# Sparse attention of the samples in steps of four samples: a decoder step on one Trainium2 core

**Profiler page.** The page is one execution under the profiler, slowest core; times in us unless marked ns, Lnnn a source line. Parts: engine busy times, 40 slices in busy tenths (PEclk is TensorE's granted clock), DMA queues, the critical chain, the costliest instruction groups (busy, mean ns, idle before and its releaser), DMA issues.

```text
span 2150.9 us, 31915 instructions
## 1 busy us (share of the span) xinstructions
PE 1977.7 (92%) x13423; PEld 1734.4 (81%) x13423; DVE 1021.7 (48%) x1429; ACT 710.4 (33%) x1179; POOL 255.9 (12%) x231
## 2 busy tenths in 40 slices
PE   5997999898989997999999979898999899999995
PEld 4785764647979567999999979887965799999995
DVE  5994774242374225544432176755522364444213
ACT  2113553233452144322222232754313332222221
POOL 2340001110230003000000121021200210000011
PEclk8996999999999998999999989999999999999998
DMA  6893005554254511222222222243551222222221
GB/s 227 335 374 139 1 1 196 192 175 162 79 166 147 196 40 49 89 88 87 86 85 87 87 63 82 89 153 128 181 186 41 77 69 88 88 88 85 87 86 59
DMA packets 59656, 254.75 MB, mean 118 GB/s; under 512 B 10224, under 2 KB 10624, under 8 KB 45904
## 3 DMA queue, kind: packets, MB, share of 16 engines
q1 hardware_dynamic: 40320, 135.39, 19.6%
q0 software_dynamic: 14656, 109.53, 13.7%
q10 hardware_dynamic: 4576, 8.34, 1.1%
HBM read 244.89 MB, written 12.68 MB: 120 GB/s over the span
## 4 chain that ended last, share of the span: by engine, by line
PE 81%; DVE 12%; ACT 4%; DMA 1%; issue 1%; POOL 0%; SPq 0%; ACTq 0%; DVEq 0%; POOLq 0%
PE ps L1576 77%; DVE work L1102 3%; PE ps L1838 2%; DVE big L1163 1%; PE ps L1744 1%; DVE work_r L1124 1%; DVE rinv L1086 1%; DVE wring_r L1116 1%; ACT whi L677 1%; DVE x L1105 1%; ACT work L848 1%; DVE mc L1537 0%; DMA cst<-in_const 0%; DMA mc<-in_cmpv,idx 0%; ACT big L882 0%
## 5 line engine op out<-in xcount | busy, mean ns | idle before, releaser
L1576 PE MATMUL ps<-work_r,whi 128*128 128x272 f32 x4352 | 761.1, 292 | 46.9 <-ACT work_r L689 27.6
L1576 PEld LDWEIGHTS ps<-work_r,whi 128*128 128x128 f32 x4352 | 632.3, 191 | 60.7 <-issue 39.9
L1576 PE MATMUL ps<-work_r,wring_r 128*128 128x272 f32 x2432 | 511.2, 292 | 0.0
L677 ACT ACTIVATE whi<-wring 128x1024 fp32r<-128x1024 f32 (+1 forms) x232 | 242.3, 1045 | 788.4 <-PE ps L1576 786.1
L1116 DVE TENSOR_TENSOR wring_r<-wring,whi 128x1024 fp32r<-128x1024 f32 (+1 forms) x232 | 283.7, 1225 | 432.7 <-ACT whi L677 432.5
L1576 PEld LDWEIGHTS ps<-work_r,wring_r 128*128 128x128 f32 x2432 | 387.7, 193 | 0.0
L1576 PE MATMUL ps<-mc_r,whi 128*128 128x272 f32 x1216 | 241.4, 288 | 0.0
L1576 PE MATMUL ps<-big_r,whi 128*128 128x272 f32 (+1 forms) x960 | 197.5, 293 | 13.0 <-DVE wring_r L1116 13.0
L1576 PEld LDWEIGHTS ps<-mc_r,whi 128*128 128x128 f32 x1216 | 187.4, 188 | 0.0
L1576 PEld LDWEIGHTS ps<-big_r,whi 128*128 128x128 f32 x960 | 154.8, 195 | 14.5 <-DVE wring_r L1116 14.3
L1576 PE MATMUL ps<-mc_r,wring_r 128*128 128x272 f32 x704 | 145.7, 288 | 0.0
(11 more groups left out here) (291 smaller groups left out, 2196.1 us busy)
## 6 DMA issues: line engine op xcount, KB each, us to landing
wring<-w_ffn SPq DMA_DIRECT2D x88, 512.0 KB, 3.5
mc<-in_memk POOLq DMA_DIRECT2D x16, 1024.0 KB, 5.4
mc<-in_memv POOLq DMA_DIRECT2D x16, 1024.0 KB, 5.1
wring<-w_down SPq DMA_DIRECT2D x32, 512.0 KB, 3.4
wring<-w_w_out SPq DMA_DIRECT2D x16, 512.0 KB, 3.7
wring<-w_mk SPq DMA_DIRECT2D x16, 512.0 KB, 3.5
wring<-w_mv SPq DMA_DIRECT2D x16, 512.0 KB, 4.1
wring<-w_xq SPq DMA_DIRECT2D x16, 512.0 KB, 3.5
```

The source lines that it names most:

```text
L677: act.activation(dst, src, ACT.Copy).then_inc(S("w_hi"), 1)
L1576: return pe.matmul(out, lhsT, rhs, start=start, stop=stop, **kw)
```

**Old kernel.**

| what | value |
|---|---|
| median of three runs | 2154.64 us |
| span of the profiled execution | 2150.9 us |
| sample attention, first matmul to the release of ScalarE at L866 | 324.69 to 532.44 us of the span |
| its first half, up to the transpose of its result | 324.69 to 427.06 us |
| TensorE busy over the span | 92% |
| VectorE / ScalarE / POOL busy | 48% / 33% / 12% |

**Reference program.**

```python
def selected_attend(q, qpos, kb, vb, idx):
    kg = gather_blocks(kb, idx)
    vg = gather_blocks(vb, idx)
    s = jnp.einsum('btgod,bgtksd->bgotks', qg, kg).astype(jnp.float32) * (dh ** -0.5)
    s = jnp.where(mask, s, NEG_INF).reshape(b, g, h // g, tq, n_top * SEL_BLOCK)
    p = jax.nn.softmax(s, axis=-1)
    o = jnp.einsum('bgotks,bgtksd->btgod', p.astype(vg.dtype), vg)
```

**Change tried.**

- The order of tiles: of a half, the first key tile of all four samples, then the second of all four; values the same. The window keys of the second half are loaded in the first half.
- A key step takes 512 keys of **four samples**: 16 transposes (four banks), four copies (ScalarE three banks, VectorE the fourth), four score matmuls in four column groups into one bank, and one VectorE move of 128 rows. There are 8 steps in a half instead of 32. The maximum of a step follows its move.
- Values are interleaved: for each row of a tile the four samples in turn; both other branches' values come after the key steps, interleaved too.
- Half of the copies of transposed probabilities go to VectorE; the first scores of the second half are moved ahead of the values of the first half, its `sc_imp` between the two halves of these values, and the last transpose of the first half into the second half's fourth step.
- `ktb` moves to the place of `spt` and holds two steps of four banks; a load of the second layer's state counts on another semaphore.

```diff
-    TILES += [("win", _hb, "k", 0)]
-    TILES += [("slc", 4 * _hb + j, "k", h) for j in range(2) for h in range(2)]
+    if not _hb:
+        TILES += [("win", 0, "k", 0)]
+    TILES += [("slc", 4 * _hb + j, "k", h) for h in range(2) for j in range(4)]
     TILES += [("win", _hb, "v", 0)]
-    TILES += [("slc", 4 * _hb + j, "k", h) for j in range(2, 4) for h in range(2)]
-    TILES += [("slc", 4 * _hb + j, "v", h) for j in range(4) for h in range(2)]
+    if not _hb:
+        TILES += [("win", 1, "k", 0)]
+    TILES += [("slc", 4 * _hb + j, "v", h) for h in range(2) for j in range(4)]
...
                 elif kind == "slc" and kv == "k":
-                    pool.wait_ge(S("kt_tr"), 4 * (2 * b + hh + 1))
+                    pool.wait_ge(S("kt_tr"), 32 * (b // 4) + 4 * (4 * hh + 3) + b % 4 + 1)
                 elif kind == "slc":
-                    pool.wait_ge(S("sv_used"), 2 * b + hh + 1)
+                    pool.wait_ge(S("sv_used"), 8 * (b // 4) + 4 * hh + b % 4 + 1)
...
+            soft_first(0)
+            for hb in range(2):
+                for k in range(8):
+                    for j in range(3):
+                        act.wait_ge(S("kt_tr"), 32 * hb + 4 * k + j + 1)
+                        if k >= 2:
+                            act.wait_ge(S("kt_sc"), 8 * hb + k - 1)
+                        act.activation(ktb[:, k % 2, j, :], ps[:, j, :], ACT.Copy).then_inc(S("kt_trc_a"), 1)
...
+                for k in range(9):
+                    if k:
+                        at, n = 512 * (k - 1), 8 * hb + k
+                        dve.wait_ge(S("kt_sc"), n)
...
                         dve.tensor_tensor(
+                            sslc[:, at:at + 512].rearrange("p (r b s) -> p r b s", r=4, s=4),
+                            ps[:, 4 + (k - 1) % 2, :].rearrange("p (r b s) -> p r b s", r=4, s=4),
...
                             ALU.add).then_inc(S("sl_ev"), 1)
+                    if k < 8:
+                        dve.wait_ge(S("kt_tr"), 32 * hb + 4 * k + 4)
...
+                        dve.tensor_copy(ktb[:, k % 2, 3, :], ps[:, 3, :]).then_inc(S("kt_trc_v"), 1)
+                    if k:
+                        dve.wait_ge(S("sl_ev"), n)
+                        dve.tensor_reduce(smx[:, k - 1:k], sslc[:, at:at + 512], AXX, ALU.max)
...
+            def k_turn(hb, k):
+                for j in range(4):
+                    if k % 4 == 0:
+                        tile_in(pe, "slc", 4 * hb + j, "k", k // 4)
+                    kt_ = place_of(TILE["slc", 4 * hb + j, "k", k // 4])
+                    if k:
+                        if j < 3:
+                            pe.wait_ge(S("kt_trc_a"), 3 * (8 * hb + k - 1) + j + 1)
+                        else:
+                            pe.wait_ge(S("kt_trc_v"), 8 * hb + k)
...
+            def k_scores(hb, k):
+
+                pe.wait_ge(S("kt_trc_a"), 3 * (8 * hb + k + 1))
+                pe.wait_ge(S("kt_trc_v"), 8 * hb + k + 1)
...
+                for j in range(4):
+                    b = 4 * hb + j
+                    last = mm(ps[32 * j:32 * j + 32, 4 + k % 2, :], qbd[:, 32 * b:32 * b + 32], ktb[:, k % 2, j, :],
+                              True, True)
...
+            s_first(0)
+            for hb in range(2):
+                for k in range(9):
+                    if k < 8:
+                        k_turn(hb, k)
+                    if k == 0 and not hb:
+                        s_imp(0)
+                    if k:
+                        k_scores(hb, k - 1)
+                    if k == 3 and hb:
+                        s_final(0)
...
+                if not hb:
+                    s_first(1)
+                for hh in range(2):
+                    pe.wait_ge(S("sp_trc_a"), 4 * hb + 2 * (hh + 1))
+                    pe.wait_ge(S("sp_trc_v"), 4 * hb + 2 * (hh + 1))
+                    vts = [tile_in(pe, "slc", 4 * hb + j, "v", hh) for j in range(4)]
+                    for r in range(16):
+                        for j in range(4):
+                            at = (16 * hh + r) * P + 32 * j
+                            last = to_rows(4 * hb + j, spt[:, at:at + 32], vts[j][:, r * P:r * P + P], selected=True)
+                            if r == 15:
+                                last.then_inc(S("sv_used"), 1)
+                    if not hb and not hh:
+                        s_imp(1)
```

More of the change, by code:

```diff
@@ L824, in soft, with soft_first @@
                                accum_out=sst[:, k, 2:3]).then_inc(S("sm_exp"), 1)
-            for hb in range(2):
+            def soft_first(hb):
                 soft(pce[:, 1:256], 3 * hb)
@@ L1277, in s_inv, with s_first @@
                 link(dve.reciprocal(sst[:, k, 3:4], sst[:, k, 2:3]))
-            dve.wait_ge(S("pa_pv"), 32)
-            for hb in range(2):
+            def s_first(hb):
                 dve.wait_ge(S("sc_sc"), hb + 1)
@@ L1311, in _ @@
+                dve.wait_ge(S("s_new"), hb + 1)
                 s_max(swin, 3 * hb + 1)
[L1313 to L1322, removed]
+            dve.wait_ge(S("pa_pv"), 32)
@@ L1323, in _ @@
+            s_first(0)
[4 more added lines that the diff above has]
+                        dve.wait_ge(S("kt_sc"), n)
+                        if hb and k == 1:
+                            dve.wait_ge(S("sp_tr"), 8)
                         dve.tensor_tensor(
-                            sslc[rows, at:at + 512].rearrange("p (r b s) -> p r b s", r=4, s=4),
-                            ps[rows, 2 + n % 2, :].rearrange("p (r b s) -> p r b s", r=4, s=4),
@@ L1781, in to_rows, with s_first @@
                 return ins
-            for hb in range(2):
+            def s_first(hb):
+                if hb:
+                    pe.wait_ge(S("sl_ev"), 8)
+                rows4 = qbd[:, 128 * hb:128 * hb + 128]
+                mm(ps[:, 4, 256:256 + TS], rows4, big[:, KWI, TP:T], True, True)
+                mm(ps[:, 4, 288:288 + TS], rows4, big[:, KSL, TP:T], True, True)
                 for j in range(4):
@@ L1852, in _, with s_final @@
-                mm(ps[:, 4, 0:TS], rows4, big[:, KSL, TP:T], True, True).then_inc(S("sl_new"), 1)
+            def s_final(hb):
+                pe.wait_ge(S("so_copied"), hb + 1)
+                pe.transpose(ps[:, 7, P * hb:P * hb + P], orow, ident).then_inc(S("so_done"), 1)
+            def k_turn(hb, k):
[3 more added lines that the diff above has]
+                    kt_ = place_of(TILE["slc", 4 * hb + j, "k", k // 4])
+                    if k:
+                        if j < 3:
+                            pe.wait_ge(S("kt_trc_a"), 3 * (8 * hb + k - 1) + j + 1)
+                        else:
+                            pe.wait_ge(S("kt_trc_v"), 8 * hb + k)
+                    elif j == 2:
+                        pe.wait_ge(S("sw_cp"), hb + 1)
+                    elif j == 3 and hb:
+                        pe.wait_ge(S("spn_trc"), 1)
+                    for r in range(4):
+                        at = (4 * (k % 4) + r) * P
+                        last = pe.transpose(ps[:, j, r * P:r * P + P], kt_[:, at:at + P], ident)
+                    last.then_inc(S("kt_tr"), 1)
@@ new lines, in _ @@
+            s_first(0)
+            for hb in range(2):
+                for k in range(9):
+                    if k < 8:
[6 more added lines that the diff above has]
+                        s_final(0)
+                pe.wait_ge(S("sc_gate"), hb + 1)
+                pe.wait_ge(S("sw_norm"), hb + 1)
+                pe.transpose(ps[0:TS, 2, 256:384], swin[:, 512:544], ident)
+                for kt in range(2):
+                    last = pe.transpose(ps[:, 2, kt * P:kt * P + P], pce[:, 1 + kt * P:1 + kt * P + P], ident)
+                last.then_inc(S("sc_tr"), 1)
+                for kt in range(4):
+                    last = pe.transpose(ps[:, 3, kt * P:kt * P + P], swin[:, kt * P:kt * P + P], ident)
+                last.then_inc(S("sw_tr"), 1)
+                pe.wait_ge(S("sc_trc"), hb + 1)
+                for kt in range(2):
+                    for j in range(4):
+                        b = 4 * hb + j
+                        to_rows(b, pst2[:, kt * P + 32 * j:kt * P + 32 * j + 32], vstore[:, b, kt * P:kt * P + P])
+                wv = tile_in(pe, "win", hb, "v", 0)
+                pe.wait_ge(S("sw_trc"), 2 * (hb + 1))
+                for j in range(4):
+                    to_rows(4 * hb + j, pwn[:, 32 * j:32 * j + 32], vnew[:, P:2 * P])
+                for kt in range(4):
+                    for j in range(4):
+                        last = to_rows(4 * hb + j, pwt[:, kt * P + 32 * j:kt * P + 32 * j + 32],
+                                       wv[:, j * 512 + kt * P:j * 512 + kt * P + P], kt == 3)
+                last.then_inc(S("sw_pv"), 1)
```

145 lines of the change are left out of this document (45 added, 100 removed).

**After the run.** New time over old: 0.972, so faster.

The changed kernel takes **2096.86 us**, median of four runs (2089.09 to 2098.33), against 2155.18 for the kernel before in the same comparison (four runs, 2154.55 to 2156.26): a ratio of 0.972, 95% interval 0.970 to 0.974. The forecast was 2087 in a range of 2071 to 2114, and "faster" at 0.96. The profiled execution has a span of 2094.1 us, 56.8 less than before.

The account below looks back on a forecast made before the run. TensorE, busy 92% of the span, was taken as the bound. Halves of 69.8 and 68.7 us make the stage 138.5 instead of 207.75, 69.2 less; with +2 behind it, 2154.6 - 67.2 = 2087.4 us, range 2071 to 2114.

Parts of the forecast that it names:

- Column groups: Scores and values of the stage: four samples in four column groups run side by side and cost TensorE like one.
- rival 1: Values: TensorE can't start matmuls every 27 ns, 78 ns a start instead; +13.4 us in each half, 2114 us; chance 0.20.
- rival 3: Column groups with their own moving tiles run one after another; some +39 us in a half, 2165 us; chance 0.03.
- The step: Each key step of four samples takes 3.14 us, set by VectorE's loop of move and copy; TensorE alone 2.9.
- Step 4's stall: Key step 4 waits for two tiles issued only when step 3 has transposed the first ones: 4.6 us in each half.
- Between the value parts: Second half of the values waits for two tiles issued at the end of the first: 8.6 us in each half.
- Rival 2: Gathers overlap less well, the second of two taking a whole 5.6 us again; five waits grow by 2.9, 2102 us; chance 0.12.
- rival 4: No clock loss, no disturbance behind the stage, steps at TensorE's 2.9 us: 2075 us; chance 0.05 for this or better.
- Maxima and softmax: After a half's key steps: maxima 2.0 us, then softmax 10.3 in the first half (with second-half scores) and 8.8 in the second.
- The clock: Lower clock after TensorE's waits of 8 us: 2.0 us in each half's values, 1.5 in the second half's step 0.
- step 0: First key step of a half: first half's scores done 13.5 us after stage start; second half's 8.2 + 3.1 + 1.5.
- Behind the stage: The memory's load comes later behind one or two key transfers of 2.7 us: +2 us (0 to 4).

**Why the prediction was right, and where it was off.**

It was right in what the change is: the stage's gain of 69.2 came out as 62.2, and the total 9.9 us above the forecast. That the total is no further off is in part luck: the stage lost 7.1 against the sum and what lies behind it 7.5, and 4.1 that no step foresaw came back ahead of it. The runs' spread was also put too small: 4.3 us were to be told from no change, and the four runs of the change alone differ by 9.2.

- **Column groups.** "I cost four samples like one" holds. 128 value instructions took 3.7 us where 3.5 to 5.5 was the mark, 10 the mark of rival 1 and 14 of rival 3. Both fall. By the 62 ns of the Trainium skill's page TensorE: Matmul & The Clock Gate (Wait — 56ns, not 53.3ns?), for a MATMUL that the microcode decodes, the 128 would take an estimated 7.9 us, which this trace does not show. The same section says that start-to-start never drops below about 25 ns; the run's mean of some 29 ns lies near that, but single starts in different groups lie closer, four within 0.02 us, and there the measurement decides.
- **The step.** Forecast 3.14, measured 3.06, with VectorE's loop as what sets it: the experiment with all copies on ScalarE took the copy out of the loop and the step fell to 2.9. So the rule cited from TensorEngine Tiling (Array Packing) of the Trainium skill, PSUM Bottleneck, described this step, by 0.17 us. The same section's advice to use both ScalarE and VectorE for the eviction holds for either kernel, as VectorE moves the scores in both; what cost time was a second eviction, the copy, in the same loop on VectorE.
- **The gathers.** Step 4's stall: forecast 4.6, measured 2.38 + 2.24. Between the value parts: forecast 8.6, measured 8.9 from the end of the first part's matmuls (379.18) to the next start. Its make-up is another: POOL issues the second tile 1.24 us behind the first, which the sum leaves out, and from its issue that tile takes 7.4 where the sum has 8.3. Rival 2 (gathers that overlap badly) falls. So does rival 4: the steps take 3.06, the clock was lost, and the loss behind the stage was there.
- **Maxima and softmax.** 2.0 and 10.3 forecast, 1.9 and 9.7 measured (363.77 to 365.69 to 375.38); 8.8 and 8.1 in the second half.
- **The clock, mis-sized.** I priced it at the values (2.0 in each half) and at the second half's step 0 (1.5), and at nothing in the key steps. Values with their wait came out as forecast. But scores behind the mask chain (332.35) and behind step 4 (348.79) took 1.86 instead of 1.0, and the transposes about them slowed too. Both stretches lie at the lower level of the clock (0.50 in their rows, below this list), behind waits of 3.66 us for the mask and of 2.38 and 2.24 for tiles. The seven further steps took 29.5 and 27.8 us instead of 26.0, and the second half's start 15.3 instead of 12.8 (0.9 of this is a key tile that came later than put in). That is 7.8, with 1.3 back in the softmax and the rest in small pieces: the stage's 7.1. The first half's step 0 came out at 13.7 for 13.5 by two errors that cancel: the mask chain began some 1.0 sooner than put in, and the lower clock cost 1.3.
- **Behind the stage, mis-sized.** Forecast +2 (0 to 4), measured +9.5. The mechanism named was there, but the load had two transfers beside it at once and took 9.0 us; up to the residual's addition 5.4 were lost. Only some 1.4 of these are the sums' own lateness (TensorE takes them 15.5 us after the stage's end instead of 14.2). The others go with two stretches at a lower granted clock (0.66 in 482.13 to 486.13, 0.79 in 498.13 to 506.13), where the kernel before runs at 1.00 up to the addition; the prediction put nothing on that. Of the other 4.1, 0.9 are lost in the rest of layer 0 and 3.2 in layer 1, which the change does not touch. All nine profiles with the new stage lose there against the one before, by 2.4 to 7.2 us. Low levels of the granted clock lie at other places there; that they are the cause was not tried, and it stays open.
- **Ahead of the stage** 4.1 us (4.7 up to its first matmul) were gained that no step of mine had; see the last section.

The two stretches of the key steps at the lower level, after the change (columns as in the earlier trace rows):

```profile
331.20:334.20 3.00, 2.96 (x13) 0.97 (x13) 0.00 (x0) 0.26 (x2) 0.00 (x0) 0.50 0.03 5
347.60:350.60 3.00, 2.92 (x13) 0.93 (x13) 0.00 (x0) 0.00 (x0) 0.00 (x0) 0.50 1.00 421
```

**What to carry to other kernels.**

When a change makes an engine use several buffers at the same rate instead of one after another, look at when they come free. Here they came free all at once, which left the next ones no time, and of some 37 us that the values gained on TensorE (four parts of 9.2) only 4.6 were left in the total until there were two more places. Buffers that other stages own and leave idle were the cure here; smaller tiles or a staggered order were not tried. A wait on TensorE was paid twice, in the wait and in the work behind it at the lower clock; and a transfer moved late can collide with the next stage's first load.

**What the runs showed of the hardware that I had not expected.**

The prompt's attention, ahead of the stage, runs the same instructions in all kernels, in part at the lower clock, and how much of it does so differs from one profile to the next (each is one execution). Stretches of 37.5 us there, in the profile before and in the one after (the number behind the engines is the granted clock):

```profile
184.50:222.00 37.50, 26.83 (x95) 18.79 (x94) 22.13 (x70) 11.08 (x32) 0.00 (x0) 0.50 0.00 1
```
```profile
186.50:224.00 37.50, 27.43 (x115) 18.13 (x116) 25.83 (x83) 13.00 (x40) 0.00 (x0) 0.64 0.00 1
```

The second has some 10 us of it at the upper level, the first none, and more matmuls fit in. Over the ten profiles the stage began between 319.2 and 324.7 us. That alone makes totals differ by some 5 us, about as much as three of the experiments measured.

Four value matmuls, one in each column group, start within 0.02 us of each other and then nothing starts for 0.09 us; a start in another group does not wait for the 0.11 us that the last one's 128 columns take. And gathers at 403 GB/s did not slow the matmuls that ran beside them: 3.8 us for the second part of the values, 3.7 for the first, beside which 108 GB/s moved.
